# Interleaving sliding-window and differential attention units in a one-core encoder trunk kernel

## Chip, cores and metric

The kernel runs on one core of a Trainium2 chip. The metric is the device time of one execution in microseconds; the time given for the kernel before is the median of three runs.

## What is computed

One layer over 512 tokens of width 1024, all in float32:

```
h   = modulate(rms_norm(x, norm1_g), shift1, scale1)       # shifts, scales, gates: silu(c) @ w_ada + b_ada
p   = h @ w_in + b_in                                      # q, k, v of both head groups; rotary on q and k
ya  = differential attention: 4 heads, v of width 128; softmax(q0 k0) - lambda * softmax(q1 k1), times v,
      a query sees all chunks of 64 up to its own; RMS norm of each head's rows
yb  = sliding attention: 8 query heads of width 64 on 2 kv heads, two chunks of 64 back, a sink per head
mix = (sigmoid(gate_a) * (ya @ w_branch_a) + sigmoid(gate_b) * (yb @ w_branch_b)) @ w_out
x   = x + g1 * mix
x   = x + g2 * MoE(modulate(rms_norm(x, norm2_g), ...))    # 64 experts, 8 of them per token, one shared expert
out = rms_norm(x, final_norm_g)
```

## The kernel before

The kernel is one program written by hand, a separate instruction stream for each engine, tied by counting semaphores. Its stages follow one another: the input projection (q, k, v), the attention stage, the branch products and the output product, router and shared expert, and then a loop over 64 experts (and a few repeats). Dense products are made of three matmuls each: weights and activations are split into a high and a low part (`three`, lines 1580 to 1582). ScalarE copies out the high part (`hi_weights`, line 696), VectorE subtracts to get the low part (`lo_weights`, line 990).

**Units.** The attention stage, which alone is touched, has 24 units, one for each 128 queries i (0 to 3) of a head. `attention_units()` gives their order: first 16 differential units (heads 0 to 3, each with i = 0 to 3), then 8 sliding units (kv heads 0 and 1, each with i = 0 to 3). A differential unit is one step, a sliding unit is two steps (two of its four query heads in each), so that there are 32 steps in all. `t_steps[u]` is the first step of unit u.

**Filler.** Work that is independent of attention is tied to the number of the step, not to the unit (`filler`, `ada_units`, `steps_of`): each step of TensorE has half a gate tile, 12 matmuls of 512 columns; steps 6, 8, 14, 22, 30 and 31 have an "ada" product as well. At odd steps ScalarE empties a gate tile (`gate_tile`, line 769), and at every fourth step (5, 9, 13, ...; step 1 too) it splits the next gate weight right after it. VectorE splits the low part at steps 2, 6, 10, ..., and sums one 1 MB block of `w_ada` (`ada_sum`, lines 1006 and 1007) at two of four steps, looking three steps ahead.

**The three queues, all written out by hand, for u = 0 to 23:**

- TensorE (lines 1733 to 1748): wait for the probabilities of unit u; `scores_of(u + 2)` (lines 1658, 1667); for each step: `turn_probs` (transposes, line 1703), the filler, `values` (lines 1716, 1724).
- ScalarE (lines 786 to 800): for each step `probs_turned` (line 763: copy the turned probabilities out of PSUM, for which `values` waits), at odd steps `gate_tile` and perhaps `hi_weights`; then `exps(u + 2)` (lines 746, 751); then, for a differential unit, `squares(u)` (lines 776 and 780: copy the output out, sum of squares).
- VectorE (the loop behind `ahead_of`): `combine(u + 1)` (lines 1130 to 1134 for a differential unit: p0/sum0 - lambda p1/sum1; lines 1138 and 1140 for a sliding one), `row_max(u + 2)` (lines 1100 to 1104, or 1108 to 1120), then `lo_weights`, `ada_sum`, `ada_tile` as the step numbers ask, then for a sliding unit `out_rows(u)` (line 1147), which waits for its `values`.

So the softmax of a unit runs two units ahead of its values: scores, row maxima (VectorE), exponentials (ScalarE), combine (VectorE), turning (TensorE), copy (ScalarE), values (TensorE). PSUM scores, SBUF probabilities and turned probabilities have two buffers each.

SyncE issues the loads of weights in the order of `weight_units()`; each waits for the slot that it fills. One gate weight and two blocks of `w_ada` come with every four steps.

Two waits count differential units only by position: ScalarE's wait on `sq_done` in `squares`, and TensorE's wait on `p_ready`.

Of the kernel before, what the change touches and what calls it, by code (L numbers as in the profile page):

```python
# [18 lines left out]
TT = S // P  # L19
HD = 64  # L20
CHUNK = 64
DA_HEADS = 4
SW_HEADS = 8
SW_KV = 2
# [44 lines left out]

def attention_units():  # L70

    return ([("da", h, i) for h in range(DA_HEADS) for i in range(TT)]
            + [("sw", g, i) for g in range(SW_KV) for i in range(TT)])


def filler(n):

    gate = [("gate", n // 2, n % 2)]
    ada = {6: 4, 8: 5, 14: 6, 22: 8, 30: 10}
    return [("ada", ada[n], 0)] + gate if n in ada else gate + [("ada", 11, 0)] if n == 31 else gate  # L80
# [26 lines left out]
def build(nc, x_d, c_d, pos_d, n1_d, n2_d, w_ada_d, b_ada_d, w_in_d, b_in_d, lam_d, dag_d, sinks_d,  # L107
# [9 lines left out]

    tiles = psum_tiles()
    tile_no = {(k, i): n for n, (k, i, _) in enumerate(tiles)}
    att = attention_units()  # L120
    NU = len(att)

# [8 lines left out]
    def steps_of(u):  # L131
        return range(t_steps[u], t_steps[u] + (1 if att[u][0] == "da" else 2)) if u < NU else ()
# [7 lines left out]
    with ExitStack() as ctx:  # L140
# [3 lines left out]
        def sem(name):  # L144
            return ctx.enter_context(nc.semaphore(name))
# [65 lines left out]
        mixed = O[:, 0:2 * S].rearrange("p (b s) -> p b s", b=2)  # L211
# [59 lines left out]
        def bank(b, n=1):  # L271
            return psum[:, b * 512:(b + n) * 512]
# [24 lines left out]
        s_done, max_ready, exp_done, p_ready = sem("s_done"), sem("max_ready"), sem("exp_done"), sem("p_ready")  # L297
        pT_done, pT_ready, pv_done, o_ready = sem("pT_done"), sem("pT_ready"), sem("pv_done"), sem("o_ready")
        sq_done, da_std, da_scaled = sem("sq_done"), sem("da_std"), sem("da_scaled")
# [370 lines left out]
        def _(act):  # L670
# [101 lines left out]
            def squares(u):  # L772

                _, h, i = att[u]
                act.wait_ge(pv_done, t_steps[u] + 1)
                act.activation(o_da[:, i, h, :], bank(O_BANK)[:, 0:P], ACT.Copy).then_inc(o_ready, 1)
                act.wait_ge(o_ready, u + 1)
                if u:
                    act.wait_ge(sq_done, u)
                act.activation(rows[:, :], o_da[:, i, h, :], ACT.Square,  # L780
                               accum_out=ssq[:, i * 4 + h:i * 4 + h + 1]).then_inc(sq_done, 1)

# [787 lines left out]
        def _(pe):  # L1570
            def weights(kind, u):

                n = unit_no[kind, u]
                _, _, q, hi = units[n]
                pe.wait_ge(w_lo_ready, products.index(n) + 1)
                return split[hi], split[q]
# [22 lines left out]
            def ada(j):  # L1599

                n = tile_no["ada", j]
                part, half = j // 2, j % 2
                acc = acc_of[part]
                freed(pe, n)
                if part in (2, 5):
                    pe.wait_ge(acc_ready, 4 * part + 2 * half + 2)
                    mm = pe.matmul(bank(n % 2), ones[:, :], acc[:, half * 512:(half + 1) * 512], start=True, stop=True)
                else:
                    for c in range(KD):
                        if c % 2 == 0:  # L1610
                            pe.wait_ge(acc_ready, 4 * part + c // 2 + 1)
                        mm = pe.matmul(bank(n % 2)[:, c:c + 1], acc[:, c * P:(c + 1) * P], ones[:, 0:1],
                                       start=True, stop=True)
                mm.then_inc(tile_done, 1)
# [16 lines left out]
            def product_tile(n, w, c, x, k0, ks, half=None):  # L1631

                if half != 1:
                    freed(pe, n)
                w = [part[:, :].rearrange("p (k f) -> p k f", k=ks) for part in w]
                for k in range(ks) if half is None else range(half * ks // 2, (half + 1) * ks // 2):
                    if n == tile_no["qk", 0]:
                        pe.wait_ge(h_lo_ready, k + 1)
                    mm = three(bank(n % 2), [part[:, k, c * P:(c + 1) * P] for part in w],
                               [part[:, k0 + k, :] for part in x], k == 0, k == ks - 1)  # L1640
                if half == 0:
                    return
                mm.then_inc(tile_done, 1)
# [4 lines left out]
            def scores_of(u):  # L1648
                kind, h, i = att[u]
                sc = bank(2 + 2 * (u % 2), 2)  # L1650
                if u >= 2:
                    pe.wait_ge(exp_done, u - 1)
                elif u == 0:
                    pe.wait_ge(roped, 5)
                if kind == "da":
                    for m in range(2):
                        a = slice(64 * m, 64 * m + 64)
                        mm = pe.matmul(sc[:, m * S:m * S + (i + 1) * P], qk[a, h, i * P:(i + 1) * P],
                                       qk[a, 4 + h, 0:(i + 1) * P], start=True, stop=True)
                else:  # L1660
                    k0, w = max(i - 1, 0) * P, min(i + 1, 2) * P
                    for r in range(4):
                        n = 4 * h + r
                        a = slice(64 * (n % 2), 64 * (n % 2) + 64)
                        keys = qk[a, 12, :] if n % 2 == h else kdup[a]
                        c0 = r % 2 * S + r // 2 * 256
                        mm = pe.matmul(sc[:, c0:c0 + w], qk[a, 8 + n // 2, i * P:(i + 1) * P],
                                       keys[:, k0:k0 + w], start=True, stop=True)
                mm.then_inc(s_done, 1)

            for u in range(9):
                if u in (4, 5, 8):
# [5 lines left out]
                    for half in range(2):  # L1678
                        n = tile_no["v", 2 * (u - 4) + half if u < 8 else 4 + half]
# [13 lines left out]
            def turn_probs(u, n):  # L1693

                kind, h, i = att[u]
                half = n - t_steps[u]
                nb = i + 1 if kind == "da" else min(i + 1, 2)
                if n:
                    pe.wait_ge(pT_ready, n)
                blocks = ([(0, b) for b in range(nb)] if kind == "da"  # L1700
                          else [(256 * (2 * half + r), b) for r in range(2) for b in range(nb)])
                for m, (c0, b) in enumerate(blocks):
                    mm = pe.transpose(bank(T_BANK)[:, m * P:(m + 1) * P],  # L1703
                                      probs[:, u % 2, c0 + b * P:c0 + (b + 1) * P], ident[:, :])
                mm.then_inc(pT_done, 1)

            def values(u, n):
                kind, h, i = att[u]
                half = n - t_steps[u]
                nb = i + 1 if kind == "da" else min(i + 1, 2)  # L1710
                pe.wait_ge(pT_ready, n + 1)
                if half == 0 and u:
                    pe.wait_ge(o_ready, u)
                if kind == "da":
                    for b in range(nb):
                        mm = pe.matmul(bank(O_BANK)[:, 0:P], pT[:, n % 2, b * P:(b + 1) * P],
                                       v_sb[:, b, h * P:(h + 1) * P], start=(b == 0), stop=(b == nb - 1))
                else:
                    k0 = max(i - 1, 0)
                    for r in range(2):  # L1720
                        o0 = (2 * half + r) * HD
                        for b in range(nb):
                            m = r * nb + b
                            mm = pe.matmul(bank(O_BANK)[:, o0:o0 + HD], pT[:, n % 2, m * P:(m + 1) * P],  # L1724
                                           v_sb[:, k0 + b, 512 + HD * h:512 + HD * h + HD],
                                           start=(b == 0), stop=(b == nb - 1))
                mm.then_inc(pv_done, 1)
# [4 lines left out]
            pe.wait_ge(free_d, v_count)  # L1732
            for u in range(NU):
                if att[u][0] == "da":
                    pe.wait_ge(p_ready, u + 1)
                else:
                    pe.wait_ge(exp_done, u + 1)
                if u + 2 < NU:
                    scores_of(u + 2)
                for n in steps_of(u):  # L1740
                    turn_probs(u, n)
                    for kind, j, half in filler(n):
                        if kind == "ada":
                            ada(j)
                        else:
                            product_tile(tile_no["gate", j], weights("gate", j // 2), j % 2, (h_hi, h_lo), 0, KD,
                                         half)
                    values(u, n)
# [45 lines left out]
            for t in range(TT):  # L1794
                for half in range(2):
                    n = tile_no["out", 2 * t + half]
# [204 lines left out]
```

## Time and profile before

| | us |
|---|---|
| median of three runs (1156.12 to 1165.03) | 1160.29 |
| the profiled execution | 1156.85 |
| its span in the trace | 1155.1 |
| attention stage, first turning of unit 0 to the last values | 166.35 to 322.1 |
| of it the 16 differential units (16 steps) | 166.35 to 249.5 |
| of it the 8 sliding units (16 steps) | 249.5 to 322.1 |

Times of rows count from the start of the span. In the timeline and in lists of waits an engine's idle time stands ahead of an instruction, with what ended it in brackets. A matmul's row gives its whole way through the array; several overlap, so what TensorE has to spend on one is the distance from its start to the start of the next.

### The profile page before, as it was taken

To read this page: it belongs to the slowest core of one execution; us is meant where nothing else is said; L and a number is where in the kernel's file an instruction comes from. 1 tells how busy PE (TensorE), PEld (TensorE's weight loads), DVE (VectorE), ACT (ScalarE), POOL (GpSimd) and SP (SyncE) were. 2 spreads that over 40 slices of the span, in tenths; PEclk is the share of its full clock that TensorE was granted. 3 is DMA by queue.
4 is the path that set the end of the run, shared out by engine and by line. 5 is a ranking of instruction groups with operands and counts; after the bars stand their busy time and mean duration, and the time that the engine had idled before them with its cause. 6 is when DMAs were issued, how large, how long until landed. Compare 5 with 4: busy or idle time off the path is not lost.

```text
span 1155.1 us, 16385 instructions
## 1 busy us (share of the span) xinstructions
PE 1063.0 (92%) x5514; PEld 863.0 (75%) x5515; DVE 955.5 (83%) x1226; ACT 753.7 (65%) x1023; POOL 301.0 (26%) x180
## 2 busy tenths in 40 slices
PE   0599998999989999999999999999999999999970
PEld 0478886778868886588888888888888888888860
DVE  4955358877766448599999999999999999999948
ACT  2486445554462113478888888888888888888842
POOL 3000000000014000134444444444434444444220
PEclk9699999999999999999999999999999999999995
DMA  8622326444453635799999999999999999999954
GB/s 322 224 73 77 106 81 211 148 161 151 161 219 110 273 142 240 253 366 377 368 391 362 388 383 385 380 383 395 388 389 384 384 377 384 386 389 353 335 178 170
DMA packets 83511, 324.85 MB, mean 281 GB/s; under 512 B 16131, under 2 KB 33662, under 8 KB 57471
## 3 DMA queue, kind: packets, MB, share of 16 engines
q1 hardware_dynamic: 62303, 284.25, 63.0%
q0 software_dynamic: 21152, 39.88, 13.2%
q8 instruction: 32, 0.52, 0.2%
q14 instruction: 24, 0.20, 0.0%
HBM read 315.12 MB, written 45.63 MB: 312 GB/s over the span
## 4 chain that ended last, share of the span: by engine, by line
PE 83%; DVE 8%; DMA 4%; ACT 3%; issue 2%; SPq 0%; DVEq 0%; POOLq 0%; ACTq 0%
PE psum L1580 22%; PE psum L1582 22%; PE psum L1581 22%; PE psum L1893 5%; PE psum L1825 2%; PE psum L1911 2%; DMA x_sb<-in_x_dram 1%; PE psum L1881 1%; DVE sums_onehot L1007 1%; PE psum L1724 1%; DMA wring<-in_w_in_dram 1%; ACT w_hi L696 1%; DVE w_lo L990 1%; PE psum L1703 1%; DVE G L1557 1%
## 5 line engine op out<-in xcount | busy, mean ns | idle before, releaser
L1581 PE MATMUL psum<-ring_r,m_hi 128*128 128x512 f32 x536 | 209.3, 390 | 0.0
L642 POOL DMA_INDIRECT ffn_sum<-gate_b,idx_i x67 | 107.0, 1597 | 355.4 <-ACT gate_b L888 344.2
L632 POOL DMA_INDIRECT G<-xn_scratch,idx_i x67 | 162.5, 2425 | 68.3 <-issue 39.3
L1312 DVE TENSOR_TENSOR ring_r<-wring,h_hi 128x2048 fp32r<-128x2048 f32 x68 | 153.0, 2290 | 6.4 <-ACT h_hi L824 2.8
L1312 DVE TENSOR_TENSOR ring_r<-wring,h_lo 128x2048 fp32r<-128x2048 f32 x66 | 148.3, 2290 | 5.1 <-ACT h_lo L824 1.5
L824 ACT ACTIVATE h_hi<-wring 128x2048 fp32r<-128x2048 f32 x68 | 126.9, 1925 | 4.3 <-DMA wring<-in_w_exp_gate_dram 4.3
L1580 PE MATMUL psum<-h_hi,w_hi 128*128 128x512 f32 x296 | 121.3, 410 | 7.7 <-ACT G L724 2.9
L824 ACT ACTIVATE h_lo<-wring 128x2048 fp32r<-128x2048 f32 x66 | 123.2, 1927 | 5.8 <-PE psum L1825 5.8
L1582 PE MATMUL psum<-h_hi,w_lo 128*128 128x512 f32 x296 | 116.6, 394 | 0.0
L1581 PE MATMUL psum<-h_lo,w_hi 128*128 128x512 f32 x296 | 116.4, 393 | 0.0
L1581 PEld LDWEIGHTS psum<-ring_r,m_hi 128*128 128x128 f32 x536 | 101.4, 189 | 19.5
L887 ACT ACTIVATE gate_b<-psum 128x512 f32<-128x512 f32 x67 | 40.2, 600 | 107.0 <-PE psum L1582 107.0
L1580 PE MATMUL psum<-h_hi,m_hi 128*128 128x512 f32 x272 | 109.5, 402 | 0.0
L1580 PE MATMUL psum<-h_lo,m_hi 128*128 128x512 f32 x264 | 106.9, 405 | 1.4 <-DVE m_hi L1305 1.4
L1582 PE MATMUL psum<-h_hi,m_hi 128*128 128x512 f32 x272 | 106.6, 392 | 0.0
L1581 PE MATMUL psum<-ring_r,O_r 128*128 128x512 f32 x268 | 105.3, 393 | 0.0
L1582 PE MATMUL psum<-h_lo,m_hi 128*128 128x512 f32 x264 | 104.2, 395 | 0.0
L1305 DVE TENSOR_TENSOR m_hi<-psum,m_hi 128x512 fp32r<-128x512 f32 x134 | 85.9, 683 | 6.6 <-ACT m_hi L870 6.6
L609 POOL MEMSET sums_onehot<- 128x1024 f32 x1 | 1.0, 957 | 311.0 <-DVEq L1227 311.0
L1324 DVE TENSOR_TENSOR ring_r<-wring,xg_r 128x2048 fp32r<-128x2048 f32 x34 | 77.6, 2283 | 0.0
L990 DVE TENSOR_TENSOR w_lo<-wring,w_hi 128x2048 fp32r<-128x2048 f32 x25 | 57.1, 2287 | 22.4 <-ACT w_hi L696 22.2
L1324 DVE TENSOR_TENSOR ring_r<-wring,O_r 128x2048 fp32r<-128x2048 f32 x33 | 75.3, 2282 | 0.0
(294 smaller groups left out, 2435.7 us busy)
## 6 DMA issues: line engine op xcount, KB each, us to landing
wring<-in_w_exp_gate_dram SPq DMA_DIRECT2D x67, 1024.0 KB, 8.5
wring<-in_w_exp_up_dram SPq DMA_DIRECT2D x67, 1024.0 KB, 11.1
wring<-in_w_exp_down_dram SPq DMA_DIRECT2D x67, 1024.0 KB, 11.7
wring<-in_w_ada_dram SPq DMA_DIRECT2D x22, 1024.0 KB, 5.9
wring<-in_w_in_dram SPq DMA_DIRECT2D x9, 1024.0 KB, 5.6
wring<-in_w_gate_dram SPq DMA_DIRECT2D x8, 1024.0 KB, 5.3
x_sb<-in_x_dram SPq DMA_DIRECT2D x8, 512.0 KB, 10.0
wring<-in_w_out_dram SPq DMA_DIRECT2D x4, 1024.0 KB, 9.3
```

Of the source, the lines that this page charges most:

```text
L632: pool.indirect_dma_start(out=x_exp[:, j % DEPTH, :], out_offset=None, in_=xn2_d[:, :], in_offset=bass.IndirectOffsetOnAxis(ap=idx_i[:, j: ...
L642: pool.indirect_dma_start(out=sum_d[j % 2][:, :], out_offset=bass.IndirectOffsetOnAxis(ap=idx_i[:, j:j + 1], axis=0), in_=y_bufs[j % 2], i ...
L824: act.activation(hi_sets[j % 2][c], slot(q), ACT.Copy).then_inc(dn_hi_ready if c == 2 else gu_hi_ready, 1)
L887: act.activation(y[:, 0:S], bank(0), ACT.Copy)
L990: dve.tensor_tensor(split[q][:, :], slot(q), split[hi][:, :].bitcast(F32), ALU.subtract).then_inc(w_lo_ready, 1)
L1305: dve.tensor_tensor(xgT_lo[:, b, part, :], bank(4 + half).rearrange("p (k s) -> p k s", k=4), xgT_hi[:, b, part, :].bitcast(F32), ALU.subt ...
L1312: dve.tensor_tensor(raw_r(q), slot(q), hi_sets[j % 2][c].bitcast(F32), ALU.subtract).then_inc(gu_lo_ready, 1)
L1324: dve.tensor_tensor(raw_r(q), slot(q), hi_sets[j % 2][2].bitcast(F32), ALU.subtract).then_inc(dn_lo_ready, 1)
L1580: pe.matmul(out, lhs[0], rhs[0], start=first, stop=False)
L1581: pe.matmul(out, lhs[0], rhs[1], start=False, stop=False)
L1582: return pe.matmul(out, lhs[1], rhs[0], start=False, stop=last)
L1893: mm = pe.transpose(bank(4, 2)[:, k * P:(k + 1) * P], x[:, k * P:(k + 1) * P], ident[:, :])
```

## The change

The order of the units becomes: four differential units (head 0), then six times one sliding unit and two differential units, then two sliding units. In numbers u: differential 0 to 3; sliding at 4, 7, 10, 13, 16, 19; the pairs of differential units 5 and 6, 8 and 9, 11 and 12, 14 and 15, 17 and 18, 20 and 21 (i = 0 and 1, or i = 2 and 3, by turns); sliding at 22 and 23. The filler keeps its step numbers. The two waits that counted by position now count the differential units up to u.

```diff
--- before.py
+++ after.py
@@ -69,8 +69,12 @@
 
 def attention_units():
 
-    return ([("da", h, i) for h in range(DA_HEADS) for i in range(TT)]
-            + [("sw", g, i) for g in range(SW_KV) for i in range(TT)])
+    da = [("da", h, i) for h in range(DA_HEADS) for i in range(TT)]
+    sw = [("sw", g, i) for g in range(SW_KV) for i in range(TT)]
+    mixed = da[:4]
+    for n in range(6):
+        mixed += [sw[n]] + da[2 * n + 4:2 * n + 6]
+    return mixed + sw[6:]
 
 
 def filler(n):
@@ -776,7 +780,7 @@
                 act.activation(o_da[:, i, h, :], bank(O_BANK)[:, 0:P], ACT.Copy).then_inc(o_ready, 1)
                 act.wait_ge(o_ready, u + 1)
                 if u:
-                    act.wait_ge(sq_done, u)
+                    act.wait_ge(sq_done, sum(1 for k, _, _ in att[:u] if k == "da"))
                 act.activation(rows[:, :], o_da[:, i, h, :], ACT.Square,
                                accum_out=ssq[:, i * 4 + h:i * 4 + h + 1]).then_inc(sq_done, 1)
 
@@ -1732,7 +1736,7 @@
             pe.wait_ge(free_d, v_count)
             for u in range(NU):
                 if att[u][0] == "da":
-                    pe.wait_ge(p_ready, u + 1)
+                    pe.wait_ge(p_ready, sum(1 for k, _, _ in att[:u + 1] if k == "da"))
                 else:
                     pe.wait_ge(exp_done, u + 1)
                 if u + 2 < NU:
```

## Rows read from the trace of the kernel before

**Rows 1.** The page: busy time, share of the span and instructions of each engine

```profile
PE 1063.0 (92%) x5514; PEld 863.0 (75%) x5515; DVE 955.5 (83%) x1226; ACT 753.7 (65%) x1023; POOL 301.0 (26%) x180
```

**Rows 2.** Windows (us; PE, PEld, DVE, ACT, POOL; clock): both kinds

```profile
166.35:249.50 83.15, 76.73 (x410) 58.04 (x408) 69.47 (x137) 45.41 (x143) 0.00 (x0) 1.00 0.54 179
249.50:322.10 72.60, 72.16 (x422) 59.93 (x420) 49.75 (x96) 37.06 (x95) 0.00 (x0) 1.00 0.48 159
```

**Rows 3.** Waits of TensorE in the attention stage: total, times, longest

```profile
PE psum L1658 <- DVE wring L1134: 4.4, 2, 3.5
PE psum L1716 <- ACT wring L763: 1.2, 2, 0.8
PE psum L1667 <- DVE wring L1134: 0.9, 1, 0.9
PE psum L1724 <- ACT wring L763: 0.3, 2, 0.2
```

**Rows 4.** Timeline of ScalarE (start, duration, engine, line) around a gate tile

```profile
195.98 0.69 ACT L769 ACTIVATE G<-psum,cols 128x512 f32<-128x512 f32 x1 [1.25 <-PE psum L1582]
196.57 1.90 ACT L696 ACTIVATE w_hi<-wring 128x2048 fp32r<-128x2048 f32 x1
198.91 0.69 ACT L746 ACTIVATE wring<-psum,att_s 128x512 f32<-128x512 f32 x1 [0.44 <-DVE att_s L1104]
...
200.25 0.27 ACT L776 ACTIVATE O<-psum 128x128 f32<-128x128 f32 x1
...
200.86 0.48 ACT L763 ACTIVATE wring<-psum 128x384 f32<-128x384 f32 x1
```

**Rows 5.** Timeline of VectorE: a differential combine; a sliding unit's row maxima

```profile
200.39 0.17 DVE L1130 RECIPROCAL att_s<-att_s 128x2 f32<-128x2 f32 x1 [1.51 <-ACT wring L746]
...
201.17 0.75 DVE L1134 SCALAR_TENSOR_TENSOR wring<-wring,att_s 128x512 f32<-128x512 f32 x1
...
245.58 0.27 DVE L1108 MEMSET psum<- 64x256 f32 x1
...
248.34 0.15 DVE L1120 TENSOR_TENSOR att_s<-small,att_s 128x4 f32<-128x4 f32 x1
```

**Rows 6.** Timeline of ScalarE: a sliding unit's exponentials and what follows

```profile
248.53 0.47 ACT L751 ACTIVATE wring<-psum,att_s 128x256 f32<-128x256 f32 x1 [0.16 <-DVE att_s L1120]
...
250.43 0.29 ACT L776 ACTIVATE O<-psum 128x128 f32<-128x128 f32 x1
```

**Rows 7.** Timeline of TensorE: turning, filler, values, scores of units

```profile
188.44 0.33 PE L1703 MATMUL psum<-ident,wring 128*128 128x128 f32 x1
188.53 0.48 PE L1580 MATMUL psum<-h_hi,w_hi 128*128 128x512 f32 x1
...
191.36 0.38 PE L1716 MATMUL psum<-wring 128*128 128x128 f32 x2
191.68 1.13 PE L1658 MATMUL psum<-wring 64*128 64x512 f32 x4
192.74 0.44 PE L1703 MATMUL psum<-ident,wring 128*128 128x128 f32 x2
...
265.20 1.00 PE L1724 MATMUL psum<-wring 128*128 128x64 f32 x8
266.12 0.37 PE L1667 MATMUL psum<-xg,wring 64*128 64x128 f32 x1
```

**Rows 8.** A gate weight's issue, ScalarE waiting for one, median time to landing

```profile
186.81 0.37 SPq L450 DMA_DIRECT2D wring<-in_w_gate_dram  x1
...
176.60 1.91 ACT L696 ACTIVATE w_hi<-wring 128x2048 fp32r<-128x2048 f32 x1 [2.01 <-DMA wring<-in_w_gate_dram]
...
wring<-in_w_gate_dram SPq DMA_DIRECT2D x7, 1024.0 KB, 5.3
```

**Rows 9.** Windows (clock: 0.50, 1.00): early stretch, longest wait

```profile
40.00:50.00 10.00, 3.58 (x16) 3.49 (x16) 9.25 (x17) 1.13 (x1) 0.00 (x0) 0.50 0.65 211
174.00:178.00 4.00, 0.54 (x7) 0.35 (x6) 3.70 (x7) 1.99 (x2) 0.00 (x0) 1.00 1.07 378
```

## The prediction

> **What bounds the kernel now.** I began with the page: TensorE is busy 92% of the span [rows 1]. Next the windows of the only stage that is touched. Over the 16 differential units TensorE is busy 76.73 of 83.15 us, VectorE 69.47; over the 8 sliding units TensorE 72.16 of 72.60 us, VectorE only 49.75 [rows 2]. So a step (half of a sliding unit, or one differential unit) costs TensorE nearly the same in both halves, 4.80 and 4.51 us, while VectorE has 84% of its time filled in the first half and 69% in the second. TensorE is the bound of the stage, and its instructions are the same in either order. What the change can touch is its idle time: 6.42 + 0.44 = 6.86 us. The list of its waits names the same sum, 4.4 + 1.2 + 0.9 + 0.3 = 6.8 us [rows 3]. The longest wait, 3.5 us, is in unit 2, at the start: VectorE is there kept by the first `w_ada` blocks. Units 0 to 3 keep their place, so this wait stays, and so does the 0.37 us behind it. What is left to gain is 6.8 - 3.5 - 0.4 = 2.9 us, a quarter of a per cent. That is the floor of the whole change; the rest of the question is what new waits it makes.
>
> **The removed waits.** About 2.6 us of the 2.9 are three waits before or inside the units i = 2, one in each head after the first (0.8 to 0.9 us). ScalarE spends 1.8 us on the gate weight right after the gate tile, and only then makes the exponentials of the unit two ahead; combine and scores come late by what is left [rows 4, 5]. With a sliding unit in that place, which lasts two steps, TensorE has work for some 9 us between `scores` and the next unit's start, so these three go. The rest, 0.3 us, lies among the sliding units behind the same weight copy [rows 3], and goes with their succession. I take -2.9 us.
>
> **The new chain.** In the new order every sliding unit S (u = 4, 7, ... 19) is followed by two differential units F and G and then the next sliding unit S'. The gate weight always falls to the second step of S. Behind it three things now stand in line on ScalarE and VectorE which were spread over long units before: the exponentials of G, the combine of G, and the row maxima of S', which VectorE makes after that combine (`combine(u + 1)` stands ahead of `row_max(u + 2)` in iteration F). Then ScalarE makes the exponentials of S' and the squares of F, both ahead of its copy of G's turned probabilities, for which TensorE's `values(G)` waits. Time zero is the moment at which TensorE has issued the last filler matmul of S. With a pair i = 2, 3:
>
> - gate tile: starts 0.20 after (195.98 against the values at 195.78 on TensorE), 0.59 to the next start, gate weight 1.80 (a 1.90 us instruction whose end is overlapped) [rows 4]: 2.59
> - exponentials of G (i = 3): 198.91 to 200.25, 1.34 [rows 4]: 3.93
> - handover 0.03, combine of G: 200.39 to 201.17 + 0.75, 1.53 [rows 5]: 5.49
> - row maxima of S': 245.58 to 248.34 + 0.15, 2.91 [rows 5]: 8.40
> - handover 0.04, exponentials of S': 248.53 to 250.43, 1.90 [rows 6]: 10.34
> - squares of F: 200.25 to 200.86, 0.61 [rows 4]; copy of the turned probabilities of G, 0.48 for three blocks, 0.58 for four by the same rate: 11.53
>
> TensorE in the same time: values of S 0.92 (265.20 to 266.12); scores of S' 1.06 (as those of i = 3, 191.68 to 192.74, the same four passes of length); F turning 0.3 (0.09 a block, 188.44 to 188.53, and a start-up), filler 2.83 (188.53 to 191.36), values 0.86 (three blocks; one block is 0.32, 191.36 to 191.68, four would be near 0.92); then of G scores of the unit i = 0 two ahead 0.43 (its share of the widths), turning 0.41, filler 2.83 [rows 7]. Sum 9.64 us. So TensorE reaches `values(G)` at 9.6, its data come at 11.5: a **new wait of 1.9 us**, in the copy of turned probabilities (line 1716 waiting for line 763). TensorE's start of G is no tighter place: the combine is done at 5.5, TensorE gets there at 5.97. This is thin (0.5 us), but what is lost there is not lost again behind it.
>
> The other places by difference. (a) Pair i = 0, 1: two exponentials, two multiplies and two blocks narrower make the chain some 1.0 us shorter, the units some 0.55 us shorter: wait 1.5. (b) Three of these pairs hold an "ada" product: a step with it costs TensorE 0.46 us (part 2, step 6) or 1.7 us (parts 3 and 4, steps 14 and 22, sixteen small matmuls), all of which counts against the wait; after a sliding unit i = 0 the values are 0.44 shorter, which counts for it. (c) If S' is a unit i = 0, its row maxima (a narrower reduction and two memsets fewer, about 1.45) and its exponentials (0.4) are shorter, and so are its scores (0.4 on TensorE). The gaps at G:
>
> - u = 6 (pair 0, 1; small ada product; S has i = 0): 1.5 - 0.46 + 0.44 = 1.45
> - u = 9 (pair 2, 3): 1.9
> - u = 12 (pair 0, 1; large ada product): 1.5 - 1.7, none
> - u = 15 (pair 2, 3; S' has i = 0): 1.9 - 1.85 + 0.4 = 0.5
> - u = 18 (pair 0, 1; large ada product; S has i = 0): 1.5 - 1.7 + 0.44 = 0.2
> - u = 21 (pair 2, 3; scores two ahead are a sliding unit's, 1.06 not 0.43): 1.9 - 0.6 = 1.3
>
> Two more. At u = 22 the row maxima of unit 23 come behind a 2.2 us weight split and combine(22): from the end of the row maxima of 22 VectorE and ScalarE need 2.2 + 0.5 + 2.9 + 1.9 + 0.6 + 0.6 = 8.7 us to the turned probabilities of step 28, TensorE 7.4 us: 1.3. At u = 3 the maxima and exponentials of unit 4 (sliding, i = 0) are longer than those of the unit i = 0 that stood there: 0.25. Sum of new waits: 1.45 + 1.9 + 0 + 0.5 + 0.2 + 1.3 + 1.3 + 0.25 = 6.9 us.
>
> **What else moves.** VectorE per four steps: about 17 us of work against TensorE's 18.8, so it recovers in S what it lags in F and G. The loads: SyncE's order is unchanged, a gate weight is issued at the end of a gate tile and wanted two steps later, 9.8 us in the old trace (186.81 to 196.57); landing takes 5.3 us in the median [rows 4, 8]. Nothing late. The low part of a gate weight is split after the row maxima of S', and by the same chain is done 2.4 to 3 us before its first filler. The last two units are sliding ones as before, and the last differential unit (u = 21) has its squares before the square root of step 28 on the same queue, so the tail with its normalisation, its table loads and its waits stays as it is. Behind the attention stage everything starts later or earlier by the same amount.
>
> **The sum.** -2.9 + 6.9 = +4.0 us. On the profiled execution (span 1155.1, time 1156.85) that is 1160.8 us. The profiled execution was 3.4 us under the median of the runs, so against the median 1160.29 the forecast is **1164 us**. The runs before spread by 4.5 us to each side, so a single kernel's median is uncertain by more than the effect; what can be told from no change is about 1%, 11.6 us.
>
> **A rule against the change.** After the longest wait, 3.5 us, the granted clock of the stretch was 1.00 (the 2.4 GHz level), with TensorE busy 0.54 of 4 us; in the stretch from 40 to 50 us, with a wait of about 9 us in it, it was 0.50 (the 1.2 GHz level) [rows 9]. The Trainium skill, page "TensorE: Matmul & The Clock Gate", section "HAM oscillation — how this bites in real kernels", says that repeated idle gaps between bursts can put the array back to half clock, and that each such gap is then paid again in slow matmuls. By it the new gaps would have to be priced at the filler after them at half clock; by the row they are not, as they are shorter than the gap that left the clock at 1.00. It is the last rival below.
>
> **Rivals.**
>
> - *The order evens VectorE out, and no new wait appears.* For it: VectorE is at 84% in one half and 69% in the other [rows 2], TensorE waits mostly for VectorE [rows 3]; in three of the six pairs an ada product or a narrow unit already hides nearly all, and were each handover and each filler only a tenth longer on TensorE's side, another would go. Against it: the chain of 11.5 against 9.6 us, made of durations that hardly vary. Time: -2.9, 1157 us.
> - *The gate weight lands late* (slower than before). The chain begins with ScalarE's copy of the weight. In the old trace this waited 2.0 us for the load once, at 176.60, where two other loads were in front of it [rows 8]. In the new order no slack is left behind it, so each us of lateness costs one. It decides from a landing of 9.8 us on; at 2 us late in each of six places the price is 12 us on top of +4: 1176 us. Against it: 5.3 us to landing in the median.
> - *The clock falls behind the waits* (slower). From the place where waits of 1 us and more repeat (u = 6, 9, 21, 22): if the 12 matmuls after each ran at half the clock, each costs 2.83 us more, and with one more filler each some 5.7 us: 4 x 2.8 to 4 x 5.7 = 11 to 23 us on top: 1175 to 1187, I take 1178.
>
> **Chances.** The worked chain (+1 to +8 us, 1161 to 1168, and the scatter of a median, some 3 us): 0.70. Evened out: 0.20. Late weight: 0.06. Clock: 0.04. The range must take in the second case and reach towards the others: 1155 to 1173 us. Faster by over 1% (under 1148.7) nothing here reaches, since the removable waits sum to 2.9: 0.02. Slower by over 1% (over 1171.9): most of the last two cases, and a long tail of the first if the p-ready wait at G or the waits of VectorE add up: 0.07. Within 1%: 0.91.
>
> **What would show it.** Right: TensorE's busy time in the stage stays at 148.9 us; the waits at line 1658 by VectorE fall to about 3.5 us; line 1716 waits for ScalarE's line 763 in units 6, 9, 15, 21, some 5 us in all, and line 1724 about 1.3 us in unit 22; the stage is 4 us longer; the granted clock stays 1.00. Wrong: no waits at line 1716 (the chain is not what it seems, first suspect the order of combine and row maxima), ScalarE's line 696 waiting for a load in the six places, a clock below 1.00, or a difference that lies behind the stage.

## The result and the profile after

Over 20 runs of each kernel the median went from 1160.97 to 1165.02 us: ratio 1.0038 with a 95% interval of 1.0026 to 1.0049, or 3.0 to 5.7 us more. The forecast was +4.0 us. On the scale of a per cent nothing happened; the interval shows that it is a loss all the same.

The profiled execution after took a span of 1168.3 us, against 1155.1. Not all of this is the change: the attention stage began at 172.3 us instead of 166.3, in code that is the same in both. Over the profiles of this study that start lay between 166.4 and 171.2 us in the old order and between 165.2 and 172.3 us in the new one. What lies behind the stage took 833.0 us before and 834.3 after, and 835.0 and 834.3 us in a second profile of each. So the stage is compared with the stage, from its first turning to its last values. This is its window (us; busy us of TensorE, its weight loads, VectorE, ScalarE, GpSimd; clock, DMA share, GB/s):

```profile
172.31:334.00 161.69, 151.76 (x830) 119.87 (x828) 119.46 (x232) 82.47 (x236) 0.00 (x0) 0.98 0.49 163
```

The stage takes 161.7 us, against 155.8 [rows 2]. Of these 5.9 us about 3.1 are idle time of TensorE (161.69 - 151.76 = 9.9 us, before 6.86) and 2.9 us are more busy time, with the same instructions. The clock column says why: 0.98, before 1.00. The waits of TensorE in the stage:

```profile
PE psum L1720 <- ACT wring L767: 4.8, 4, 2.0
PE psum L1671 <- DVE wring L1138: 3.5, 1, 3.5
PE psum L1728 <- ACT wring L767: 1.4, 1, 1.4
```

Line numbers have moved by four: 1720 is the `values` of differential units, 1728 that of sliding ones, 1671 the scores, and 767 ScalarE's copy of the turned probabilities. The long wait of 3.5 us is where it was [rows 3], at the start of unit 2, where the scores of unit 4 are made; the waits for a combine are gone (there were two of 0.9 us), and the waits for the copy of turned probabilities, 1.5 us in sum before, are 6.2 us in sum and stand in other places. Their places in TensorE's timeline are units 6, 9, 15, 21 and 22:

```profile
213.31 0.71 PE L1720 MATMUL psum<-wring 128*128 128x128 f32 x4 [1.03 <-ACT wring L767]
...
234.92 1.16 PE L1720 MATMUL psum<-wring 128*128 128x128 f32 x8 [2.02 <-ACT wring L767]
...
273.62 1.16 PE L1720 MATMUL psum<-wring 128*128 128x128 f32 x8 [0.40 <-ACT wring L767]
...
313.24 1.16 PE L1720 MATMUL psum<-wring 128*128 128x128 f32 x8 [1.38 <-ACT wring L767]
...
318.97 1.10 PE L1728 MATMUL psum<-wring 128*128 128x64 f32 x8 [1.38 <-ACT wring L767]
```

Forecast for these places were 1.45, 1.9, 0.5, 1.3 and 1.3 us, measured 1.0, 2.0, 0.4, 1.4 and 1.4. The chain behind the 2.0 us can be read off ScalarE's and VectorE's timelines: gate tile at 223.38, weight copy at 223.97, exponentials of unit 9 at 225.77; then ScalarE is idle for 4.17 us, because VectorE makes the combine of 9 first and the row maxima of unit 10 after it; then the exponentials of 10, the squares of 8, and at 234.29 the copy for which TensorE has been waiting since 232.9.

```profile
223.38 0.69 ACT L773 ACTIVATE G<-psum,cols 128x512 f32<-128x512 f32 x1 [2.17 <-PE psum L1586]
223.97 1.90 ACT L700 ACTIVATE w_hi<-wring 128x2048 fp32r<-128x2048 f32 x1
225.77 0.68 ACT L750 ACTIVATE wring<-psum,att_s 128x512 f32<-128x512 f32 x1
...
231.76 0.47 ACT L755 ACTIVATE wring<-psum,att_s 128x256 f32<-128x256 f32 x1 [4.17 <-DVE att_s L1124]
...
233.67 0.29 ACT L780 ACTIVATE O<-psum 128x128 f32<-128x128 f32 x1
...
234.29 0.58 ACT L767 ACTIVATE wring<-psum 128x512 f32<-128x512 f32 x1
```

```profile
227.24 0.17 DVE L1134 RECIPROCAL att_s<-att_s 128x2 f32<-128x2 f32 x1 [2.60 <-ACT wring L750]
...
228.02 0.75 DVE L1138 SCALAR_TENSOR_TENSOR wring<-wring,att_s 128x512 f32<-128x512 f32 x1
228.81 0.27 DVE L1112 MEMSET psum<- 64x256 f32 x1
...
231.57 0.15 DVE L1124 TENSOR_TENSOR att_s<-small,att_s 128x4 f32<-128x4 f32 x1
```

And the clock: right behind the long wait it stood at its lower level, 1.2 GHz; in these 4 us TensorE ran 17 matmuls:

```profile
184.00:188.00 4.00, 4.00 (x17) 3.29 (x18) 2.38 (x5) 2.79 (x9) 0.00 (x0) 0.50 0.72 277
```

In the profile before, the stretch with the same wait had 1.00 [rows 9], and so had the 4 us behind it, with more matmuls:

```profile
178.00:182.00 4.00, 3.63 (x20) 2.66 (x19) 2.38 (x5) 2.91 (x9) 0.00 (x0) 1.00 0.71 279
```

Whether this belongs to the new order was the first open question.

### The profile page after: what moved, and what is told of

Read it like the earlier page. It is cut to its first block, busy times and chain, and to the rows that moved or that the text cites. A ratio compares the mean times of both kernels' runs of the same rounds, so it can differ in the third digit from the quotient of the medians.

```text
span 1168.3 us, 16385 instructions
## 1 busy us (share of the span) xinstructions
PE 1069.3 (92%) x5514; PEld 867.1 (74%) x5515; DVE 957.0 (82%) x1226; ACT 754.2 (65%) x1023; POOL 301.5 (26%) x180
## 4 chain that ended last, share of the span: by engine, by line
PE 83%; DVE 7%; ACT 4%; DMA 4%; issue 2%; SPq 0%; ACTq 0%; DVEq 0%; POOLq 0%
PE psum L1584 22%; PE psum L1586 22%; PE psum L1585 22%; PE psum L1897 5%; PE psum L1829 2%; PE psum L1915 2%; DMA x_sb<-in_x_dram 2%; PE psum L1885 1%; ACT w_hi L700 1%; ACT wring L755 1%; PE psum L1707 1%; DVE G L1561 1%; DVE O L1011 1%; DVE sums_onehot L1011 1%; PE psum L1728 1%
## 5 line engine op out<-in xcount | busy, mean ns | idle before, releaser
L1316 DVE TENSOR_TENSOR ring_r<-wring,h_lo 128x2048 fp32r<-128x2048 f32 x66 | 148.3, 2288 | 5.0 <-ACT h_lo L828 1.5
L1584 PEld LDWEIGHTS psum<-h_hi,w_hi 128*128 128x128 f32 x296 | 57.5, 194 | 24.9 <-issue 9.7
```

Source lines behind the costliest of these rows:

```text
L1316: dve.tensor_tensor(raw_r(q), slot(q), hi_sets[j % 2][c].bitcast(F32), ALU.subtract).then_inc(gu_lo_ready, 1)
L1584: pe.matmul(out, lhs[0], rhs[0], start=first, stop=False)
```

## The experiments

The theory is the chain of the prediction. Its rivals: VectorE's amount of work in the two short units makes the waits, whatever the order on its queue and on ScalarE's; or the clock makes the loss. All ratios are to the kernel before; in the changed kernel S is a sliding unit, F and G the two differential ones behind it, S' the next sliding one.

**a_again: the changed kernel once more.**

> The changed kernel once more, for a second profile. Theory: 1.004 of the kernel before; in its profile the waits at line 1720 and 1728 are again 1.0, 2.0, 0.4, 1.4 and 1.4 us (6.2 in sum), since they come from one chain of fixed durations. The granted clock may or may not fall to 0.50 behind the longest wait (3.5 us, at unit 3's scores), which both kernels have. Rival (the fallen clock is a consequence of the new order and makes the half of the loss): the clock falls again at the same place, and never in the kernel before.

Ratio 1.0041 (1.0023 to 1.0058). The waits came out to the tenth:

```profile
PE psum L1720 <- ACT wring L767: 4.8, 4, 2.0
PE psum L1671 <- DVE wring L1138: 3.3, 1, 3.3
PE psum L1728 <- ACT wring L767: 1.4, 1, 1.4
```

The clock fell behind the long wait again (stage: idle 9.7, busy 151.7 us).

**b_again: the kernel before once more.**

> The kernel before once more, for a second profile of it. Ratio 1.000. TensorE idle 6.8 us in the stage again. Theory (the clock may fall behind the 3.3 to 3.5 us wait in either order, by chance): it falls here or it does not, the busy time of the stage is 148.9 or some 2.8 us more. Rival (the fall belongs to the new order): it does not fall.

Ratio 1.0004 (0.9985 to 1.0024). The clock fell here too, at the same place, as two windows of it show:

```profile
178.00:182.00 4.00, 2.73 (x11) 2.21 (x12) 2.70 (x6) 2.52 (x4) 0.00 (x0) 0.53 0.99 382
182.00:186.00 4.00, 4.00 (x15) 3.23 (x14) 3.08 (x7) 2.49 (x11) 0.00 (x0) 0.61 0.21 87
```

So the fall does not belong to the new order. Over the nine profiles of this study with a wait of 3.0 to 3.5 us at this place (four of the old order, five of the new), it fell behind it in six, two of the old and four of the new. The busy time of the stage was 151.6 us, 2.7 more than before. But the old order paid back part of it, since its idle time was 5.1 us and not 6.9: the long wait was 0.4 us shorter, and the 0.37 us behind it and the wait for the combine of unit 6 are missing:

```profile
PE psum L1658 <- DVE wring L1134: 3.1, 1, 3.1
PE psum L1667 <- DVE wring L1134: 0.9, 1, 0.9
PE psum L1716 <- ACT wring L763: 0.7, 1, 0.7
```

The stage took 156.7 us, against 161.4 and 161.7 us of the new order with the fallen clock: 4.7 to 5.0 us apart.

**a_hi_late: the weight copy leaves the head of the chain.**

```diff
                     gate_tile(j)
-                    if j % 2 == 0:
-                        hi_weights(...)
             if u + 2 < NU:
                 exps(u + 2)
             if att[u][0] == "da":
                 squares(u)
+            for n in steps_of(u):
+                if n % 4 == 1:
+                    hi_weights(...)
```

> The changed order, with ScalarE's copy of the gate weight (hi_weights) behind the exponentials and squares of its unit instead of ahead of them. Theory (chain: gate tile, weight copy 1.8, exponentials of G, combine, row maxima of S', exponentials of S', squares, copy of turned probabilities): the chain loses 1.8 us, so the four waits at line 1720 fall from 4.8 us in sum to 0.2 or less; the one in unit 22 (1.4 us) stays. 4.6 us less than the changed kernel, ratio to the kernel before 1.000 (0.999 to 1.001). Rival (VectorE, with row maxima, weight split and sum in two short units, is the bound there, whatever ScalarE does): the waits stay, 1.004. Rival (clock): 1.004 as well.

Ratio 0.9976 (0.9965 to 0.9987), better than the 1.000 expected, and as far as the waits go what the chain says: 0.6 us at the differential values (0.2 or less was expected; 0.37 of it is the old wait in unit 2 and 0.21 is in unit 9), 1.2 us in unit 22.

```profile
PE psum L1672 <- DVE wring L1139: 3.0, 1, 3.0
PE psum L1729 <- ACT wring L767: 1.2, 1, 1.2
PE psum L1721 <- ACT wring L767: 0.6, 2, 0.4
```

Idle in the stage: 4.8 us against 9.7, 4.9 us less, for 4.6 forecast. The ratio moved by 0.0065, 7.5 us; what is more than 4.9 us I can only partly lay to the clock (busy 149.9 us in this profile, 151.7 in a_again's).

**a_max_first: the row maxima of S' ahead of the combine of G.**

```diff
+            maxima_first = u + 2 < NU and att[u + 2][0] == "sw" and att[u + 1][0] == "da"
+            if maxima_first:
+                row_max(u + 2)
             if u + 1 < NU:
                 combine(u + 1)
-            if u + 2 < NU:
+            if u + 2 < NU and not maxima_first:
                 row_max(u + 2)
```

> The changed order, with VectorE making the row maxima of a sliding unit S' ahead of the combine of the differential unit G before it (they don't depend on one another). Theory: the maxima no longer stand behind exponentials and combine of G, so the turned probabilities of G come in time; in exchange the combine of G ends at 6.5 us instead of 5.5 behind the end of S, and TensorE waits for it 0.9 us at unit 6 and 0.6 at units 9 and 21 (line 1662 or 1671). The wait of unit 22 falls to 0.1, as its maxima are early too. New waits 2.2 us in sum instead of 6.2: ratio 1.0003 (0.999 to 1.0015). Rival (it is the sum of VectorE's work, not its order): 1.004.

Ratio 0.9976 (0.9957 to 0.9995), better than the range that was expected. In this profile the clock stayed at 1.00 in the stage (busy 148.3 us, 151.7 in a_again's), so not all of the 7.5 us against a_again is the chain's; the idle time, 5.1 us against 9.7, is. VectorE has the same work, in another order, and the waits at the copy are gone; two of 0.65 us at combines came, as the chain says for units 9 and 21 (the 0.9 at unit 6 did not). So the amount of work on VectorE, by itself, is not the cause; its order is part of it.

```profile
PE psum L1674 <- DVE wring L1138: 4.0, 2, 3.4
PE psum L1665 <- DVE wring L1138: 0.7, 1, 0.7
PE psum L1723 <- ACT wring L767: 0.2, 1, 0.2
```

**a_delay: 1.1 us more at the head of the chain.** In the six sliding units from u = 4 to 19, ScalarE copies half of the gate weight twice:

```diff
+                if kind == "gate" and u >= 2:
+                    act.activation(split[hi][:, 0:UNIT // 2], slot(q)[:, 0:UNIT // 2], ACT.Copy).then_inc(act_step, 1)
+                    act.wait_ge(act_step, u - 1)
                 act.activation(split[hi][:, :], slot(q), ACT.Copy).then_inc(w_hi_ready, 1)
```

> The changed order with half of each gate weight (from the second on in the stage) copied twice by ScalarE, some 1.1 us more at the head of the chain in the six sliding units, with no work of TensorE or VectorE added. Theory (no slack behind this copy): the waits at line 1720 grow by about 1.1 us each where there was one, and to about 1 us where the ada product hid it: 4.8 us becomes 10 to 11 us, the wait of unit 22 stays at 1.4. Ratio 1.0041 + 0.005 = 1.009 (1.0075 to 1.011). Rival (VectorE's or TensorE's load makes the waits, ScalarE has room): 1.004 to 1.005.

Ratio 1.0084 (1.0067 to 1.0100). The edit costs ScalarE 1.08 us each time:

```profile
219.94 1.05 ACT L701 ACTIVATE w_hi<-wring 128x1024 fp32r<-128x1024 f32 x1
221.02 1.92 ACT L703 ACTIVATE w_hi<-wring 128x2048 fp32r<-128x2048 f32 x1
```

```profile
PE psum L1723 <- ACT wring L770: 9.3, 9, 2.3
PE psum L1674 <- DVE wring L1141: 3.5, 2, 3.3
PE psum L1731 <- ACT wring L770: 1.4, 1, 1.4
PE psum L1665 <- DVE wring L1141: 0.7, 3, 0.3
```

TensorE's waits at the copies went from 6.2 to 10.7 us (those of the differential units to 9.3, for 10 to 11 expected), and 0.9 us came at combines; idle in the stage is 14.9 us against 9.7. Six copies of 1.08 us are 6.5 us, so four fifths of a pure load on ScalarE arrive on TensorE. ScalarE is busy about half the time in this stage, and has hardly any room at this place.

**b_hi_late and b_sums_defer: what made the waits of the old order.** The prediction put the waits of 0.8 to 0.9 us that the change removes down to ScalarE's weight copy. VectorE's timeline of the kernel before speaks for something else: a sum in eight pieces, which ends at 195.76, directly ahead of the combine of unit 6 (its exponentials were ready at 193.9), and TensorE's wait ended with that combine.

```profile
192.50 3.26 DVE L1007 SCALAR_TENSOR_TENSOR sums_onehot<-wring,small,sums_onehot 128x256 f32<-128x256 f32 x8
195.90 0.17 DVE L1130 RECIPROCAL att_s<-att_s 128x2 f32<-128x2 f32 x1
```

The first edit is that of a_hi_late, in the old order. The second moves VectorE's sums of iterations 1 to 13:

```diff
             if u + 1 < NU:
                 combine(u + 1)
+            while deferred:
+                ada_sum(deferred.pop(0))
             if u + 2 < NU:
                 row_max(u + 2)
...
+            if 1 <= u <= 13:
+                deferred += sums
```

> The old order, with ScalarE's copy of the gate weight behind exponentials and squares. The prediction held that the three waits of 0.8 to 0.9 us before units i = 2 came from this copy. By that, they go: 2.5 us less, ratio 0.998. Rival: they come from VectorE, which ends a sum of 3.3 us just before the combine of unit i = 2, while ScalarE has idle time behind its copy in the old order. Then the combine waits stay or shrink only because TensorE now waits some 1.6 us more in unit 2 of a head for the turned probabilities behind the moved copy: ratio 1.001 to 1.005.

> The old order, with VectorE making each sum of w_ada blocks of iterations 1 to 13 one place later, behind the next iteration's combine and ahead of its row maxima. If VectorE's sums ahead of the combine cause the three waits of 0.8 to 0.9 us, they go: TensorE idle 4.3 us instead of 6.8, ratio 0.998. If ScalarE's weight copy causes them, nothing changes: 1.000.

b_hi_late: 0.9993 (0.9976 to 1.0010), no difference; the interval reaches the 0.998 of the one expectation as well as the 1.001 of the other. The combine waits were gone, and one wait at the turned probabilities, of 0.66 and 0.80 us, stood in each of heads 1 and 2 (the rival expected some 1.6 us). This profile has the fallen clock, under which b_again too had lost one of the combine waits, so it doesn't show alone what the copy did. b_sums_defer: 1.0043 (1.0026 to 1.0060), slower, where 0.998 or 1.000 was expected, with 9.7 us idle for 4.3. The waits for combines are indeed gone, but the sums now delay row maxima and the "ada" products, and larger waits stand at four places (lines 1613 and 1618 are `ada`, 1722 is `values`):

```profile
201.30 1.10 PE L1613 MATMUL psum<-sums_onehot,ones 128*128 128x512 f32 x2 [1.35 <-DVE sums_onehot L1007]
...
206.29 0.94 PE L1722 MATMUL psum<-wring 128*128 128x128 f32 x6 [1.13 <-ACT wring L763]
...
227.69 0.94 PE L1722 MATMUL psum<-wring 128*128 128x128 f32 x6 [2.35 <-ACT wring L763]
...
244.29 1.92 PE L1618 MATMUL psum<-ones,xg 128*128 128x1 f32 x16 [0.73 <-DVE xg L1007]
```

So the sum ahead of the combine was the last step of the wait at line 1658, and the place one iteration later is no free place for it. VectorE is filled to 84% in the differential half [rows 2], and the waits that were removed by moving its work reappeared.

The three waits of the old order are not of one kind. The one at unit 6 is VectorE's: in b_start_hi below, where the copy is moved and the clock stays at 1.00, it stands at 0.8 us, with the same sum directly ahead of the combine. The one at unit 14 (236.83, line 1667) has the same shape, a sum of 3.26 us that ends at 235.30 directly ahead of the combine, while the weight copy starts only at 236.12; but it is gone in b_start_hi, and VectorE had been idle for 2.0 us at the combine of unit 11 because the exponentials stood behind a weight copy. So ScalarE's copy seems to have a share in that one, by making VectorE late. The third, in unit 10, is what the prediction said: ScalarE works without a gap from the weight copy over exponentials and squares to the copy at 220.91 for which TensorE waits.

```profile
217.16 1.91 ACT L696 ACTIVATE w_hi<-wring 128x2048 fp32r<-128x2048 f32 x1
218.96 0.68 ACT L746 ACTIVATE wring<-psum,att_s 128x512 f32<-128x512 f32 x1
```

```profile
221.43 0.94 PE L1716 MATMUL psum<-wring 128*128 128x128 f32 x6 [0.79 <-ACT wring L763]
```

**a_start, a_all, a_best, b_start_hi: towards a better version.** The other part is the long wait, where VectorE sits in iteration 0 on the loads of the first two `w_ada` blocks of the stage. The edit makes these two sums one iteration later, behind the combine of unit 2:

```diff
         def ahead_of(u):
-            return min(steps_of(u)[-1] + 3, n_steps)
+            return min(steps_of(u)[-1] + 3, n_steps) if u else 1
```

> The changed order, with the first two sums of w_ada blocks, for whose loads VectorE waits, moved from iteration 0 to iteration 1, behind the combine of unit 2. The 3.5 us wait at the scores of unit 5 goes, but ScalarE's copy of the gate weight still waits for its load ahead of the exponentials of unit 3, so about 2.1 us of it come back one unit later: 1.4 us less, ratio 1.0026. If a fallen clock behind the 3.5 us wait costs 2.9 us in part of the executions of the changed kernel, this is saved as well: down to 1.000.

Alone, in the new order: 1.0031 (1.0018 to 1.0044), a gain of 1 us on a_again that can't be told from none. The wait came back in another place as forecast, 2.7 us at the copy of unit 2's probabilities (forecast 2.1), since ScalarE sits on the load of the gate weight ahead of the exponentials; and the clock fell at this one too (0.50 from 180.6 to 186.6 us).

> The new order with all three edits: weight copy behind the exponentials, row maxima of a sliding unit ahead of the combine, first sums one iteration later. The 3.4 us wait goes, as now nothing on ScalarE stands in front of the exponentials of unit 3; left are some 0.65 us at two or three combines: TensorE idle 1.5 to 2 us in the stage. No wait is long enough for the clock to fall, so that busy time is 148.3 to 148.9. Ratio 0.9945 (0.9935 to 0.996). If the long wait returns in another place (ScalarE waits for the first gate weight), 0.9975 as with either edit alone.

a_all: 0.9948 (0.9929 to 0.9968). No long wait, the clock at 1.00, busy 148.2 us, idle 3.2 us (more than the 1.5 to 2 expected), of which 3.0 are these:

```profile
183.71 0.94 PE L1724 MATMUL psum<-wring 128*128 128x128 f32 x6 [0.67 <-ACT wring L767]
185.63 0.49 PE L1666 MATMUL psum<-wring 64*128 64x128 f32 x4 [0.99 <-DVE wring L1139]
...
223.34 0.49 PE L1666 MATMUL psum<-wring 64*128 64x128 f32 x4 [0.65 <-DVE wring L1139]
...
298.85 0.48 PE L1675 MATMUL psum<-xg,wring 64*128 64x256 f32 x1 [0.66 <-DVE wring L1139]
```

With the weight copy out of the way the row maxima need not go first; where they do, they cost a wait for the combine. a_best keeps this order for unit 22 alone (`maxima_first = u + 2 == NU - 2`):

> The new order with weight copy behind the exponentials and first sums one iteration later, and the row maxima ahead of the combine only for unit 22, where nothing else helps. Against the variant with all three edits the 1.0 us wait at unit 3's combine and the 0.65 us at unit 9's go, and 0.2 us at line 1720 comes back: TensorE idle 1.5 to 2 us in the stage instead of 3.15, busy 148.3: ratio 0.994 (0.9925 to 0.996). Rival (what is won here shows up as another wait): idle stays near 3 us, 0.995.

a_best: **0.9921 (0.9904 to 0.9939)**, 9.2 us under the kernel before and the fastest here, a little under the expected range (0.9925 to 0.996). Idle 1.6 us:

```profile
PE psum L1724 <- ACT wring L767: 0.8, 2, 0.6
PE psum L1675 <- DVE wring L1139: 0.7, 1, 0.7
```

> The old order with two of the three edits (first sums one iteration later, weight copy behind the exponentials). If the gain of the variants of the new order came from the long wait and its clock alone, the old order gets as much: idle 2.5 to 4 us, busy 148.9, ratio 0.996 (0.995 to 0.998), some 1 to 2 us behind the new order with its edits, since the waits of the differential half stay.

b_start_hi: 0.9944 (0.9925 to 0.9962), for 0.996 expected. So some 70% of the gain can be had in the old order, with two edits that have nothing to do with the order. Its idle time is 4.1 us:

```profile
PE psum L1717 <- ACT wring L763: 2.9, 3, 1.3
PE psum L1659 <- DVE wring L1135: 0.8, 1, 0.8
```

The two intervals overlap, so that the new order is faster than the old one, once its chain is cut, is likely and not shown. In the profiles its idle time in the stage is 2.5 us less, but its busy time is 1.2 us more (150.0 against 148.9, with a fall of the clock in it), and the stage is 1.3 us shorter. The old order was not run with the third edit.

## Why the prediction was right, and where it was not

- *The bound.* TensorE bounds the stage and only its idle time can change: right for the idle time. That its busy time would stay at 148.9 us was wrong for this profile (151.8), by the clock.
- *The new chain* (+6.9 us). Right, place by place, and shown from three sides: the chain shortened at its head (a_hi_late, 4.9 us less idle), its middle reordered (a_max_first, 4.6 less), its head lengthened (a_delay, 5.2 more). Measured 6.2 us. Too large were unit 6 (1.45, measured 1.0), unit 3 (0.25) and unit 18 (0.2), with no wait there, all estimated by differences of widths and not from rows of the same shape.
- *The removed waits* (-2.9 us). The size held (they are absent after), but the reason given holds for one of three: "ScalarE spends 1.8 us on the gate weight right after the gate tile, and only then makes the exponentials" describes the wait in unit 10 (0.8 us) and not the one ahead of unit 6, nor directly the one ahead of unit 14 (0.9 us each). There VectorE's sum of 3.3 us was the last thing, and the weight copy began after it. So what a sliding unit in that place gives is, as I read it, time for VectorE. That "the 0.37 us behind" the long wait stays was wrong as well: it is in neither profile of the new kernel, both of which have the fallen clock there, and in the old order it went with the clock (b_again).
- *The sum.* 3.1 us more idle time in the two profiles, +4.0 forecast, 3.0 to 5.7 measured. That the number lies so near the middle is in part luck, since the clock, which the sum took as steady, moved as much as 2.9 us in a single profile. The pairs of profiles in which the clock fell in both orders differ by 4.7 to 5.0 us. My reading is that in the differential half of the old order VectorE is nearly the bound, so that a slow stretch of TensorE lets it catch up and costs 0.9 us in all (stage 156.7 against 155.8), while the new order's chain starts with the end of TensorE's own filler and gives nothing back. This is argued from one profile of each kind; there is none of the new kernel with the clock at 1.00.
- *The clock.* The forecast that it stays at 1.00 failed. The rival "the clock falls behind the waits" named the new waits of 1 to 2 us; the fall came behind the long wait that both orders have. The row on which it was dismissed (clock 1.00 in the stretch of a 3.5 us wait) showed one of two outcomes. Six of nine profiles have the clock down behind this wait, with 2.7 us of extra busy time in b_again. The rule weighed there, from the Trainium skill, "TensorE: Matmul & The Clock Gate", section "HAM oscillation — how this bites in real kernels" (idle gaps can put the array back to half clock, and the matmuls behind them pay), is borne out by these six and not by the other three. The waits in that section's example are about as long as the long wait here or longer, so it bears on that one, and not on the new waits of 0.4 to 2.0 us, to which the prediction applied it. Behind those no row of the new kernel's two profiles shows a fall. The other rivals fell: no gate weight was late in the six sliding units, and the new waits did appear.

## What to carry to other kernels

Interleaving long and short units evens an engine's load, but a wait is made by the order of single steps on two queues: write the chain from the last released event to the first consumer in times, against what TensorE does meanwhile, for each place where the neighbours differ. Work that nobody waits for soon (here a weight copy of 1.8 us) belongs behind the steps that someone waits for, but what this is worth depends on the order: alone it gave 0.65% in the new order and nothing in the old. So when an order is changed all such placements have to be looked at again: the new order was 0.4% slower than the old or, with three moved steps, 0.8% faster, of which the old order with two of them had 0.6%. One profile shows one outcome of the clock; before a rival is dismissed by a clock row, look at a second profile of the same kernel.

## What was not expected of the hardware

The granted clock fell at places without any long wait, too. In a_best TensorE did not wait more than 0.65 us anywhere in the stage, yet behind the first product of sixteen single-column matmuls (step 14, from 235.90 us on, 1.88 us) a window had 0.63:

```profile
238.00:242.00 4.00, 4.00 (x12) 3.14 (x12) 3.87 (x6) 2.03 (x9) 0.00 (x0) 0.63 0.00 0
```

The same happened behind that product in the profiles of a_start and b_sums_defer (0.59 and 0.62 in 4 us; in b_sums_defer a wait of 0.7 us stood ahead of it), and not in the ten others. Those matmuls count as busy time in every view; what sets the clock apart here is not shown. Busy time in a_best was 150.0 us, in a_all 148.2. In a_delay's profile the clock also fell behind the 2.3 us wait of unit 9 (0.73 from 230 to 234 us), and not behind the 2.0 us wait in the same unit in the profiles of after, a_again and a_start. One profile does not tell whether the longer wait made the difference.
